# Waiting once for two units of the split weight stream in a four-branch decoder step

### What is the reference?

```python
def _layer(x, ...):
    h = _rms_norm(x, norm_g)
    z = h @ w_in                                   # 2048 x (14*512 + 8 + 4*2048)
    (ret_q, ret_k, ret_v, ret_gate, gdn_qkv, gdn_gate, gdn_a, gdn_b,
     sc_b, sc_c, sc_h, sc_gate, pool_u, pool_gate, merge_logits) = jnp.split(z, idx, axis=-1)
    y_ret  = retention(rope(ret_q), rope(ret_k), ret_v) * silu(ret_gate)
    y_gdn  = gated_delta(silu(causal_conv(gdn_qkv)), ...) * silu(gdn_gate)
    y_sc   = sc_b * causal_conv(sc_c * sc_h) * silu(sc_gate)
    y_pool = pooled_mix(pool_u) * silu(pool_gate)
    ys = jnp.stack([y_ret, y_gdn, y_sc, y_pool], axis=2)
    proj = jnp.einsum('btnc,ncd->btnd', ys, w_branch)          # 4 x 512 x 2048
    gates = jax.nn.sigmoid(merge_logits.reshape(Bn, T, 4, 2048))
    return x + jnp.sum(gates * proj, axis=2) @ w_out           # 2048 x 2048
```

### What does the change do?

TensorE waits on `lo_ready` only at units of even number within a turn, and then for two units, itself and the next. The odd unit follows with no wait of its own. All turns have an even number of units and start at an even one. Nothing else is touched: not the ring, the splits, the loads or the matmuls.

```diff
@@ -1307,7 +1307,8 @@
                 ub = pe.snap(l * UNITS + off + i * per)
 
                 def unit(j, bank, hi, lo, k0, first, last):
-                    pe.wait_ge(lo_ready, ub + j + 1 + RING)
+                    if j % 2 == 0:
+                        pe.wait_ge(lo_ready, ub + j + 2 + RING)
                     product(bank, j % RING, hi, lo, k0, first, last)
                 return unit
```

### What does the profiler show before the change?

How to read it: one execution, slowest core, us unless ns; L and a number is a source line. 1 busy time by engine, 2 the same in 40 slices (tenths; PEclk the granted TensorE clock), 3 DMA queues, 4 the chain that set the end, 5 groups by cost and what they waited for, 6 DMA issues and landing times.

```text
span 2049.6 us, 50596 instructions
## 1 busy us (share of the span) xinstructions
PE 1992.3 (97%) x16294; PEld 1976.0 (96%) x16294; DVE 1346.1 (66%) x2608; ACT 1113.6 (54%) x2045; POOL 186.5 (9%) x345
## 2 busy tenths in 40 slices
PE   6999999999999999999999999999999999999996
PEld 6999999999999999999999999999999999999996
DVE  7887566755656556666678766676565656566666
ACT  5556556645455555555555655655464645455554
POOL 2111110110101010000011210001010100100000
PEclk9999999999999999999999999999999999999998
DMA  6655555555554545665656555655555555566664
GB/s 209 190 175 172 157 181 162 184 160 156 154 172 135 176 140 167 188 180 180 184 172 184 171 173 155 190 164 175 165 162 160 162 155 149 160 175 179 178 184 161
DMA packets 183252, 348.13 MB, mean 170 GB/s; under 512 B 20592, under 2 KB 20720, under 8 KB 182992
## 3 DMA queue, kind: packets, MB, share of 16 engines
q1 hardware_dynamic: 177552, 326.45, 53.4%
q0 software_dynamic: 5568, 19.80, 3.0%
HBM read 333.61 MB, written 12.56 MB: 169 GB/s over the span
## 4 chain that ended last, share of the span: by engine, by line
PE 90%; DVE 4%; issue 3%; ACT 2%; DMA 1%; DVEq 0%; ACTq 0%; SPq 0%
PE acc L1301 27%; PE acc L1302 27%; PE acc L1303 26%; DMA raw<-w_stream 1%; PE side L1514 1%; PE side L1488 1%; DVE wlo L829 1%; PE side L1512 1%; PE side L1505 1%; ACT whi L540 1%; PE side L1396 1%; PE side L1495 1%; PE side L1402 1%; PE side L1358 1%; DVE act_lo L841 0%
## 5 line engine op out<-in xcount | busy, mean ns | idle before, releaser
L829 DVE TENSOR_TENSOR wlo<-raw,whi 128x512 fp32r<-128x512 f32 x1219 | 828.3, 694 | 488.4 <-ACT whi L540 481.4
L540 ACT ACTIVATE whi<-raw 128x512 fp32r<-128x512 f32 x1219 | 751.5, 628 | 643.7 <-PE acc L1303 553.9
L1301 PE MATMUL acc<-act_hi,whi 128*128 128x264 f32 x3328 | 972.6, 292 | 40.1 <-issue 19.6
L1303 PE MATMUL acc<-act_hi,wlo 128*128 128x264 f32 x3328 | 947.8, 285 | 0.0
L1302 PE MATMUL acc<-act_lo,whi 128*128 128x264 f32 x3328 | 947.2, 285 | 0.0
L1301 PEld LDWEIGHTS acc<-act_hi,whi 128*128 128x128 f32 x3328 | 631.8, 190 | 48.2 <-issue 35.9
L1302 PEld LDWEIGHTS acc<-act_lo,whi 128*128 128x128 f32 x3328 | 632.8, 190 | 0.9
L1303 PEld LDWEIGHTS acc<-act_hi,wlo 128*128 128x128 f32 x3328 | 629.4, 189 | 0.0
L1301 PE MATMUL acc<-y_hi,whi 128*128 128x264 f32 x1536 | 439.9, 286 | 0.0
L1302 PE MATMUL acc<-y_lo,whi 128*128 128x264 f32 x1536 | 435.4, 283 | 0.0
L1303 PE MATMUL acc<-y_hi,wlo 128*128 128x264 f32 x1536 | 434.8, 283 | 0.0
(11 more groups left out here) (267 smaller groups left out, 1438.2 us busy)
## 6 DMA issues: line engine op xcount, KB each, us to landing
raw<-w_stream SPq DMA_DIRECT2D x1220, 256.0 KB, 2.8
state<-ret_in POOLq DMA_DIRECT2D x8, 512.0 KB, 5.5
s_ret<-state POOLq DMA_DIRECT2D x8, 512.0 KB, 4.6
state<-gdn_in POOLq DMA_DIRECT2D x8, 512.0 KB, 5.4
s_gdn<-state POOLq DMA_DIRECT2D x8, 512.0 KB, 6.1
x<-x_in SPq DMA_DIRECT2D x4, 528.0 KB, 6.5
y_out<-wide SPq DMA_DIRECT2D x4, 396.0 KB, 2.8
con<-consts SPq DMA_DIRECT2D x1, 1582.0 KB, 11.8
```

Of the source, the lines that this page charges most:

```text
L540: sc.activation(whi[:, s, :], raw[:, s, :], ACT.Copy).then_inc(hi_ready, 1)
L829: ve.tensor_tensor(wlo[:, s, :], raw[:, s, :], whi[:, s, :].bitcast(F32), ALU.subtract).then_inc(lo_ready, 1)
L1301: mm(acc[bank][:, 0:N], w_h, hi[:, k0 + k, :], start=first and k == 0, stop=False)
L1303: op = mm(acc[bank][:, 0:N], w_l, hi[:, k0 + k, :], start=False, stop=last and k == UK - 1)
```

### How fast was the old version?

| | before |
|---|---|
| time, median of 3 runs (lowest to highest) | 2051.46 us (2049.89 to 2052.07) |
| profiled execution, span | 2049.6 us |
| mean granted TensorE clock | 0.993 of full |
| TensorE busy (matmul) | 1992.3 us, 97% |
| VectorE busy | 1346.1 us, 66% |
| ScalarE busy | 1113.6 us, 54% |
| GpSimd busy | 186.5 us, 9% |
| chain that ended last | TensorE 90%, VectorE 4%, issue 3%, ScalarE 2%, DMA 1% |
| `wlo` pass on VectorE, 1219 times | 694 ns each |
| `whi` pass on ScalarE, 1219 times | 628 ns each |

### Did it help?

The kernel with the change takes 2154.14 us (median of 4 runs, 2152.42 to 2156.24) against 2051.3 us before: 1.05 times as long, 95% interval 1.0488 to 1.0512, or 103 us more.

The account below looks back on a forecast made before the run. The prediction took TensorE's work on the weight stream, at close to full clock, as the bound. Output projection 10, short convolution 18, other stages 10, less 1 gained, made 37 us more: 2088 us, range 2066 to 2118.

Parts of the forecast that it names:

- The removed waits are off the path: Whole kernel: the 608 removed waits leave no gap on TensorE, so removing them gains at most 1 or 2 us.
- The odd unit is wanted one unit earlier, and that costs: All stages: TensorE wants the odd unit of each pair 1.45 us earlier; the resulting delays were put at 10, 18 and 10 us.
- Output projection: 0.3 us in each of 32 blocks, 10 us: Output projection: the wanted unit's difference, first of three, comes 0.3 us after its pair's start, in 32 blocks: 10 us.
- Short convolution: 0.7 us at the pair of units 10 and 11, 1.5 us at the end of a turn, 18 us: Short convolution: unit 11 0.7 us late, next turn's unit 3 1.5 us more; 2.2 us in 8 turns, 18 us.
- Retention, pooling and merges: 10 us together: Retention projection, pooling and merge stages: chains of the same kind, slack estimated from the other two stages, 10 us together.
- The sum, 37 us, and the range up to 2118 us: Whole kernel: 10 + 18 + 10 - 1 = 37 us more, 2088 us, range 2066 to 2118; slower 0.91.
- The other side: one late unit gives the rest of its block slack, so the delays do not add up, and the issue gaps shrink: Whole kernel, strongest counter-case: delays do not add up, 19.6 us of issue gaps shrink by a few, 2046 us; faster 0.03.

### Why was the prediction wrong in size and right in direction?

Main cause of the outcome, 103 us more: with one wait for two units of the weight stream (12 matmuls each), TensorE wants the odd unit of each pair one unit of work, 1.45 us, earlier than before, and in every stage some of these units have their split (`whi` on ScalarE, `wlo` on VectorE) in program order behind other work that ends just in time for the old demand; for the output projection a kernel shows this, for the other stages it is read from the traces. TensorE, which works almost without a break otherwise, then stands still. With all 1216 waits in place but the even ones asking for two units the kernel took 2153.5 us, like the change itself (2154.1 us against 2051.3 us before). With the waits for two units at the odd places, covering the even unit behind them, it took 2095.4 us.

Point by point:

- *The removed waits are off the path.* Right. Where nothing was late, a unit of the output projection starts 1.44 to 1.46 us after the one before, in both kernels and with or without a wait between them.
- *The odd unit is wanted one unit earlier, and that costs.* Right, and the reason for the whole loss. Moving the split of one unit ahead of the squares in the output projection, with the pairs kept, brought 13 us back (2141.2 us); so it is the order of work and not the number of slots that made the unit late there.
- *Output projection: 0.3 us in each of 32 blocks, 10 us.* The lateness was right: 0.27 us in a block of the trace after (a unit due at 1071.22 us starts at 1071.49), and 0.19 to 0.45 us in the others. Measured were 15.3 us: the sum had no term for the restart after each stop, a further 0.11 us (the second matmul follows 0.23 us after the first, not 0.12), which is 3.5 us in 32 blocks; the first turn of each layer loses 0.6 us more at its entry, and the ends of the two layers cost 1.1 us together.
- *Short convolution: 0.7 us at the pair of units 10 and 11, 1.5 us at the end of a turn, 18 us.* The first was right (0.78 us). In the second a step failed: of the 2.6 us by which unit 3's difference comes after the start of unit 2, it took about 1 as waited for already. Before the change unit 3 started only 0.05 us after its difference was there, but TensorE had waited for it no more than some 0.2 us: unit 2 and the attention products behind it filled the rest (2.63 us from unit 2 to unit 3, and 2.45 us where nothing is late). With the change nearly all of it is lost, 1.9 us at unit 2 and 0.6 us at unit 0, the pair before it at the seam of two turns, which was left out. That the six places with a wait at unit 2 (the first turn of a layer has none) lost 11.6 us where eight times 1.5 us had been forecast is luck. In five of the six the clock fell too, for 1.3 to 1.5 us more, together 7 us that no term stood for. The stage lost 31.4 us.
- *Retention, pooling and merges: 10 us together.* This is the step that failed by most: the term was set by likeness to the other two, with no row of these stages behind it. They lost 49.5 us (9.9, 19.5, 17.3 and 2.8), and the first stage, which the sum leaves out, 7.1 us. With the change in the short convolution and pooling alone the kernel lost 52 us.
- *The sum, 37 us, and the range up to 2118 us.* Too small by a factor of 2.8. Of the missing 66 us, 47 lie in the stages without a row (39.5 us beyond the 10, and the first stage), 13 in the short convolution and 5 in the output projection.
- *The other side: one late unit gives the rest of its block slack, so the delays do not add up, and the issue gaps shrink.* Right in part, but no time was gained. In the trace of the kernel before, without the first four units, 159 odd units have their difference too late for the start of their even unit; their delays add up to an estimated 130 us (the difference's end plus 0.05 us, less that start), and 103 us were lost, restarts and the lower clock included. So that trace, read pair by pair, would have given the size far better than the 37 us. The issue gaps fell from 19.6 to 12.3 us, but to 12.1 us with all the waits back too, so not because waits were missing.

Pooling shows such a pair. ScalarE, VectorE and TensorE in the kernel before, third turn of the stage (timeline; start us, us):

```profile
371.89 0.63 ACT L540 ACTIVATE whi<-raw 128x512 fp32r<-128x512 f32 x1 [0.37 <-DMA raw<-w_stream]
...
372.39 1.78 DVE L1082 TENSOR_TENSOR share<-share 128x398 f32<-128x398 f32 x3 [0.21 <-DVE ab_q L1056]
...
373.76 0.28 PE L1301 MATMUL acc<-act_hi,whi 128*128 128x264 f32 x1
...
374.84 1.37 DVE L829 TENSOR_TENSOR wlo<-raw,whi 128x512 fp32r<-128x512 f32 x2
...
375.58 0.39 PE L1301 MATMUL acc<-act_hi,whi 128*128 128x264 f32 x1 [0.21 <-DVE wlo L829]
```

The same place with the change (timeline):

```profile
404.11 1.78 DVE L1082 TENSOR_TENSOR share<-share 128x398 f32<-128x398 f32 x3 [0.21 <-DVE ab_q L1056]
...
405.37 0.28 PE L1303 MATMUL acc<-act_hi,wlo 128*128 128x264 f32 x1
...
406.56 1.97 DVE L829 TENSOR_TENSOR wlo<-raw,whi 128x512 fp32r<-128x512 f32 x3
...
407.30 0.39 PE L1301 MATMUL acc<-act_hi,whi 128*128 128x264 f32 x1 [1.65 <-DVE wlo L829]
```

Before, `whi` of unit 7 is ready at 372.52, but VectorE is making window sums; unit 6 runs from 373.76, the difference of unit 7 comes at 374.84 to 375.53, behind the sums and three short steps, and unit 7 starts at 375.58. Even then it was 0.37 us late (1.82 us from unit 6 to unit 7, not 1.45). After, unit 6 must wait for that same difference: it starts at 407.30 instead of 405.49, 1.8 us late, and the 1.45 us of unit 6 no longer run beside the sums. Where the odd unit was just in time or late, as here, the pair loses what lay between the two starts: a whole unit and the side products behind it.

In the traces 33 us of the 103 are not in TensorE's idle time but in its busy time: stops shorter than the drawn tail of a matmul, restarts, and the lower clock. A list of waits alone finds too little; the distance between the starts of successive units finds all of it.

What stays open: only in the output projection was a split moved. For the other stages the reason is read from the traces alone. Against a ring that is too short speaks the trace of the kernel before: for each of the 159 late units the slot was free and the load had landed so early that two passes made at once would have been done 0.1 to 3.8 us (in the middle 1.3 us) before the even unit's start, worked out from the rows of the loads, splits and matmuls. No kernel with more slots was run.

### What carries over to other kernels?

Before a wait is made coarser, take for each wait the time between the arrival of what it waits for and the start of the consumer, everywhere in the kernel: joining two waits takes one unit of work away from that margin, and a margin smaller than that turns into a stop. The waits saved here were worth nothing measurable: with all of them back the kernel took 2153.5 us, without them 2154.1 us. If waits are joined all the same, put the pair so that the second unit is the one that is early, and move its producer ahead of work that nobody waits for.

### What did the runs show of the hardware?

The granted clock of TensorE fell after a stop. In the short convolution TensorE had been idle for 1.77 us; then matmuls came 0.22 us apart instead of 0.12, and the granted clock was 0.59 of full over the next 4.2 us, most of it the lower of the two levels, 1.2 GHz. The stretch from unit 2 to unit 3 took 4.17 us where it took 2.63 us at 2.4 GHz. Over the whole kernel the clock not granted comes to an estimated 14 us before (1 - 0.993, times 2049.6 us) and 24 us after (1 - 0.989, times 2152.9 us), so some 10 of the 103 us, an estimate from the rounded means. The rule that TensorE's clock drops to half when the engine idles stands in the Trainium skill, "TensorE: Matmul & The Clock Gate", What's actually happening; the rows here agree, with 0.22 us from matmul to matmul after the stop and 0.12 us in the stream. Not every stop lowered the clock: after the 1.65 us in pooling the matmuls went on 0.12 us apart, and at the same place of the short convolution in one turn of the second layer, after a stop as long, unit 2 to unit 3 took 2.56 us. Why the clock fell in five of these six places and not in the sixth stays open.

A stop also has a price of its own: in the trace after, the first two matmuls of a unit that a stop held up mostly start 0.22 to 0.23 us apart, against 0.12 us in the stream.
